# First attention's heads in pairs on halves of the array, and chunk squares added on VectorE

**Profile.** The page is one execution under the profiler, slowest core; times in us unless marked ns, Lnnn a source line. Parts: engine busy times, 40 slices in busy tenths (PEclk is TensorE's granted clock), DMA queues, the critical chain, the costliest instruction groups (busy, mean ns, idle before and its releaser), DMA issues. The chain is left out here.

```text
span 2117.3 us, 26211 instructions
## 1 busy us (share of the span) xinstructions
PE 2063.6 (97%) x9730; PEld 1305.9 (62%) x9731; DVE 570.1 (27%) x1251; ACT 402.8 (19%) x776; POOL 6.1 (0%) x23
## 2 busy tenths in 40 slices
PE   8999999999999999999999999999999999999999
PEld 7678333333343344333333777888888877888888
DVE  4634111111121121111111366220000893220001
ACT  3532221111211121122112122320000222310000
POOL 0000000000000000000000000000000000000000
PEclk9999999999999999999999999999999999999999
DMA  8254999999999998999999732524444433334420
GB/s 323 79 199 168 419 421 422 422 421 422 422 351 407 422 399 332 423 421 420 422 422 422 293 119 100 199 100 156 143 158 156 163 120 120 119 119 156 145 77 21
DMA packets 79187, 562.35 MB, mean 266 GB/s; under 512 B 9072, under 2 KB 9456, under 8 KB 11664
## 3 DMA queue, kind: packets, MB, share of 16 engines
q1 hardware_dynamic: 78208, 554.95, 65.9%
q0 software_dynamic: 912, 6.42, 0.8%
HBM read 557.14 MB, written 4.19 MB: 265 GB/s over the span
## 5 line engine op out<-in xcount | busy, mean ns | idle before, releaser
L472 PE MATMUL bank<-xn,ring 128*128 128x256 f32 x2144 | 470.2, 380 | 0.9 <-ACT B L1299 0.6
L472 PEld LDWEIGHTS bank<-xn,ring 128*128 128x128 f32 x2144 | 407.6, 190 | 61.9 <-issue 5.6
L864 PE MATMUL bank<-ring,B 128*64 128x512 f32 x1912 | 425.2, 596 | 17.3 <-DMA ring<-in_stream 15.8
L1299 ACT ACTIVATE B<-bank 128x512 f32<-128x512 f32 (+3 forms) x294 | 152.4, 530 | 1170.4 <-PE bank L472 425.9
L864 PEld LDWEIGHTS bank<-ring,B 128*64 128x64 f32 x1912 | 131.3, 137 | 289.2 <-issue 233.4
L883 PE MATMUL bank<-ring,B 128*64 128x512 f32 x928 | 205.5, 595 | 0.0
L1205 PE MATMUL bank<-B,ring 128*128 128x256 f32 x704 | 155.2, 379 | 0.0
L1205 PEld LDWEIGHTS bank<-B,ring 128*128 128x128 f32 x704 | 133.8, 190 | 18.2
L883 PEld LDWEIGHTS bank<-ring,B 128*64 128x64 f32 x928 | 64.1, 137 | 120.8 <-issue 120.8
L2077 DVE TENSOR_TENSOR B<-bank,mbias 128x512 f32<-128x512 f32 x34 | 23.5, 691 | 395.0 <-PE bank L849 349.8
L472 PE MATMUL bank<-xg,ring 128*128 128x256 f32 x416 | 100.2, 396 | 10.6 <-DMA ring<-in_stream 9.3
(11 more groups left out here) (325 smaller groups left out, 1492.8 us busy)
## 6 DMA issues: line engine op xcount, KB each, us to landing
ring<-in_stream SPq DMA_DIRECT2D x519, 1024.0 KB, 15.5
mem_kv<-ring POOLq DMA_DIRECT2D x2, 1024.0 KB, 7.2
B<-mem_kv POOLq DMA_DIRECT2D x2, 1024.0 KB, 6.7
xT<-in_x SPq DMA_DIRECT2D x1, 1024.0 KB, 5.0
ring<-in_mem SPq DMA_DIRECT2D x1, 1024.0 KB, 17.4
mem_kv<-xg POOLq DMA_DIRECT2D x1, 1024.0 KB, 4.3
xn<-in_stream SPq DMA_DIRECT2D x2, 512.0 KB, 22.0
sq<-in_stream SPq DMA_DIRECT2D x2, 512.0 KB, 20.6
```

Of the source, the lines that this page charges most:

```text
L472: mm = pe.matmul(dst[:, m, :], tile(u, m * C + k), rhs[:, k, :], start=(k == 0), stop=(k == C - 1))
L864: mm = pe.matmul(PS[4 + kind][NARROW * h:NARROW * (h + 1), :], xs[:, k % 4, NARROW * (k // 4):NARROW * (k // 4 + 1)], weights(e, j, kk, h) ...
L1299: return act.activation(out_, in_, fn, **kw)
```

**Old kernel.**

- median of 3 runs: 2119.89 us (2118.51 to 2120.28)
- profiled execution, its own time: 2119.1 us
- its span: 2117.3 us
- granted TensorE clock, mean: 0.997
- busy: PE, PEld, DVE, ACT: 97%, 62%, 27%, 19%
- HBM traffic: 265 GB/s over the span

**Task.**

```
# first block: 8 query heads of 64, 2 key heads
s = einsum('bqkgd,bskd->bkgqs', qb, k) * 64 ** -0.5
p = softmax(s)
o = einsum('bkgqs,bskd->bqkgd', p, v)

# second block, each layer: 4 heads of 256
q = rmsnorm((hn @ wq).reshape(b, t, 4, 256), q_gain)
k = rmsnorm((memn @ wk).reshape(b, m, 4, 256), k_gain)
v = (memn @ wv).reshape(b, m, 4, 256)
p = softmax(einsum('bthd,bmhd->bhtm', q, k) * 256 ** -0.5)
o = einsum('bhtm,bmhd->bthd', p, v)
```

**Patch.** The eight heads of the first attention go in four pairs. A pair is query chunk p with both key groups: its score matmuls take 64 rows of the array each, its output matmuls 64 columns each, and they alternate between the halves. Outputs of a pair go into one bank, and one copy empties it. The scores of the next pair are issued behind an odd head's transposes. VectorE adds the two 256-column chunks of the squared keys (first attention) and of the squared queries (both cross attentions), so that a sum takes two matmuls in place of four; key sums stand one head later, all in bank 5, and ScalarE takes their square root from there. The diff, less the list of semaphore names:

```diff
@@ -679,33 +680,63 @@
 
             def key_sums(l, j, bank, col):
 
-                pe.wait_ge(S["cksq_ready"], 4 * l + j + 1)
+                chunks = (0, 1) if l else (0,)
+                if l:
+                    pe.wait_ge(S["cksq_ready"], 4 * l + j + 1)
+                else:
+                    pe.wait_ge(S["cksum_ready"], j + 1)
                 for b in range(2):
-                    for c in range(2):
+                    for c in chunks:
                         mm = pe.matmul(PS[bank][:, col + b:col + b + 1],
                                        tsq[:, j % 2, c * T + b * P:c * T + (b + 1) * P],
-                                       tb("ones")[:, 0:1], start=(c == 0), stop=(c == 1))
+                                       tb("ones")[:, 0:1], start=(c == 0), stop=(c == chunks[-1]))
                 mm.then_inc(S["ksum_mm"], 1)
 
-            def fill_sum(a):
-                if 2 <= a < 6:
-                    key_sums(0, a - 2, 4 + a % 2, T)
-
-
-            def score1(a, bank):
-                pe.wait_ge(S["qn_ready"], 3)
+
+            def paired_scores(p):
+
+                if p:
+                    pe.wait_ge(S["exp_done"], 2 * p)
+                else:
+                    pe.wait_ge(S["qn_ready"], 3)
                 for b in range(2):
-                    mm = pe.matmul(bank[:, b, :], qg[:, a % 4, b * P:(b + 1) * P], kz[:, a // 4, :],
-                                   start=True, stop=True)
-                return mm
-
-            def output1(a, bank):
+                    for h in range(2):
+                        rows = slice(64 * h, 64 * (h + 1))
+                        mm = pe.matmul(two(2 + h)[:, b, :], qg[rows, p, b * P:(b + 1) * P], kz[rows, h, :],
+                                       start=True, stop=True)
+                        if b:
+                            mm.then_inc(S["score_mm"], 1)
+
+            def paired_outputs(p):
+
+                pe.wait_ge(S["pT_ready"], 2 * p + 2)
+                if p:
+                    pe.wait_ge(S["o_ready"], 2 * p)
                 for kb in range(2):
-                    mm = pe.matmul(bank[:, 0, :], vt1[:, kb, :], pT[:, a % 2, kb, :], start=(kb == 0),
-                                   stop=(kb == 1))
-                return mm
-
-            heads(0, 8, score1, output1, memory_fill, fill_sum)
+                    for h in range(2):
+                        rows = slice(64 * h, 64 * (h + 1))
+                        mm = pe.matmul(two(4)[rows, 0, :], vt1[:, kb, rows], pT[:, h, kb, :],
+                                       start=(kb == 0), stop=(kb == 1))
+                        if kb:
+                            mm.then_inc(S["o_mm"], 1)
+
+            paired_scores(0)
+            for a in range(8):
+                memory_fill(a)
+                pe.wait_ge(S["probs_ready"], a + 1)
+                if a >= 2:
+                    pe.wait_ge(S["pT_ready"], a - 1)
+                for kb in range(2):
+                    for b in range(2):
+                        mm = pe.transpose(two(6 + a % 2)[:, kb, b * P:(b + 1) * P],
+                                          prob[:, a % 2, b, kb * P:(kb + 1) * P], tb("ident"))
+                mm.then_inc(S["pT_mm"], 1)
+                if a % 2 and a < 7:
+                    paired_scores(a // 2 + 1)
+                if 3 <= a < 7:
+                    key_sums(0, a - 3, 5, 2 * (a - 3))
+                if a % 2:
+                    paired_outputs(a // 2)
             LRU, ATT = (4, 5, 6, 7), (0, 1, 2, 3)
             pe.wait_ge(S["ck_raw"], 4)
             pe.wait_ge(S["ostd_ready"], 1)
@@ -1170,12 +1201,11 @@
 
             def head_sum(p, bank):
 
-                pe.wait_ge(S["cqsq_ready"], p + 1)
+                pe.wait_ge(S["cqsum_ready"], p + 1)
                 for b in range(2):
                     at = T + 2 * (p % 4) + b
-                    for c in range(2):
-                        mm = pe.matmul(bank[:, at:at + 1], tsq[:, p % 2, c * T + b * P:c * T + (b + 1) * P],
-                                       tb("ones")[:, 0:1], start=(c == 0), stop=(c == 1))
+                    mm = pe.matmul(bank[:, at:at + 1], tsq[:, p % 2, b * P:(b + 1) * P],
+                                   tb("ones")[:, 0:1], start=True, stop=True)
                 mm.then_inc(S["cqstat_mm"], 1)
 
             def ffn(l):
@@ -1426,10 +1456,6 @@
                     last = f(kst[l][:, 2 * j + c, :], two(bank)[:, c, :], ACT.Identity, scale=V(f"ckg{l}", c))
                 last.then_inc(S["ck_raw"], 1)
 
-            def key_sum(j, bank):
-                act.wait_ge(S["ksum_mm"], j + 1)
-                chain.mark(f(ksum[:, 2 * j:2 * j + 2], PS[bank][:, T:T + 2], ACT.Copy))
-
             def group_deviation(g, bank):
                 act.wait_ge(S["ostat_mm"], 2 - g)
                 f(std[:, T * g:T * (g + 1)], bank[:, 0:T], ACT.Sqrt, scale=1.0 / 512, bias=V("eps5"))\
@@ -1445,12 +1471,9 @@
                     f(sq[:, 4:8, :], xc[:, :, :], ACT.Square).then_inc(S["osq_ready"], 1)
                 if a == 6:
                     group_deviation(1, PS[1])
-                    chain.settle()
-                    f(ksum[:, 0:8], ksum[:, 0:8], ACT.Sqrt, scale=1.0 / T, bias=V("eps6")).then_inc(S["kstd_ready"], 1)
-
-            def fill_sum(a):
-                if 2 <= a < 6:
-                    key_sum(a - 2, 4 + a % 2)
+                if a == 7:
+                    act.wait_ge(S["ksum_mm"], 4)
+                    f(ksum[:, 0:8], PS[5][:, 0:8], ACT.Sqrt, scale=1.0 / T, bias=V("eps6")).then_inc(S["kstd_ready"], 1)
 
             for i in range(2):
                 copy_values(0, i, i)
@@ -1459,10 +1482,33 @@
             act.wait_ge(S["m_ready"], 2)
             f(gtmp[:, :, :], gtmp[:, :, :], ACT.Sigmoid, scale=2.0 * float(np.sqrt(2.0 / np.pi)))\
                 .then_inc(S["mult_ready"], 1)
-            heads(0, 8, 0.125, lambda a: two(2 + a % 2),
-                  lambda a, bank: f(at1[64 * (a // 4):64 * (a // 4) + 64, a % 4, :],
-                                    bank[64 * (a // 4):64 * (a // 4) + 64, 0, :], ACT.Copy),
-                  memory_fill, fill_sum)
+
+            def paired_exps(a):
+
+                act.wait_ge(S["nmax_ready"], a + 1)
+                if a >= 2:
+                    act.wait_ge(S["pT_mm"], a - 1)
+                    act.wait_ge(S["probs_ready"], a - 1)
+                for b in range(2):
+                    e_ = f(prob[:, a % 2, b, :], two(2 + a % 2)[:, b, :], ACT.Exp, scale=0.125,
+                           bias=small[:, 2 * (a % 2) + b:2 * (a % 2) + b + 1],
+                           accum_out=small[:, 4 + 2 * (a % 2) + b:5 + 2 * (a % 2) + b])
+                e_.then_inc(S["exp_done"], 1)
+
+            paired_exps(0)
+            paired_exps(1)
+            for a in range(8):
+                memory_fill(a)
+                act.wait_ge(S["pT_mm"], a + 1)
+                if a >= 2:
+                    act.wait_ge(S["o_mm"], a - 1)
+                f(pT[:, a % 2, :, :], two(6 + a % 2), ACT.Copy).then_inc(S["pT_ready"], 1)
+                if a % 2 and a < 7:
+                    paired_exps(a + 1)
+                    paired_exps(a + 2)
+                if a % 2:
+                    act.wait_ge(S["o_mm"], a + 1)
+                    f(at1[:, a // 2, :], two(4)[:, 0, :], ACT.Copy).then_inc(S["o_ready"], 2)
 
             act.wait_ge(S["o_ready"], 8)
             f(sq[:, 0:4, :], at1[:, :, :], ACT.Square).then_inc(S["osq_ready"], 1)
@@ -1806,7 +1852,7 @@
                     gains(n, j, gain)
                     add_squares(n, j)
 
-            def heads(first, count, scale, between=None, sparse=False):
+            def heads(first, count, scale, between=None, sparse=False, paired=False):
 
                 def maxima(a):
                     dve.wait_ge(S["score_mm"], a + 1)
@@ -1842,9 +1888,12 @@
                 for a in range(first, first + count):
                     if between:
                         between(a)
+                    if paired and a % 2 and a + 2 < first + count:
+                        maxima(a + 1)
+                        maxima(a + 2)
                     if a + 1 < first + count:
                         divide(a + 1)
-                    if a + 2 < first + count:
+                    if not paired and a + 2 < first + count:
                         maxima(a + 2)
 
             dve.wait_ge(S["x_loaded"], 48)
@@ -1941,8 +1990,15 @@
             dve.wait_ge(S["mult_ready"], 1)
             link(tt(ii[:, :, :], ii[:, :, :], th[:, :, :], ALU.mult))
 
+            def add_chunks(p, done):
+
+                tt(tsq[:, p % 2, 0:T], tsq[:, p % 2, 0:T], tsq[:, p % 2, T:2 * T], ALU.add).then_inc(done, 1)
+
             def lru_tail(a):
 
+                if 3 <= a < 7:
+                    dve.wait_ge(S["cksq_ready"], a - 2)
+                    add_chunks(a - 3, S["cksum_ready"])
                 if a < 4:
                     c = a
```

(11 more changed lines are left out.)

**Forecast.** TensorE's own order was taken to bound the kernel where the change acts. The attention's 8.4 us plus 2.6 for query sums gave 11.0 saved; the forecast was 2109.5 us, range 2106 to 2114.

**Outcome.** Run time stayed within half a per cent, down by 0.4%.

The changed kernel took 2111.54 us (median of 5, 2109.11 to 2113.47) against 2119.89 us before (2118.51 to 2120.28): 8.35 us less, a ratio of 0.996 with a 95% interval of 0.9949 to 0.9971. The profiled execution took 2109.71 us, with a span of 2107.6 us against 2117.3.

What follows compares the result with a forecast made beforehand.

Steps and rivals of the forecast that it cites:

- The gaps between key fills: First attention, three gaps between memory key fills: 6.6 us instead of 3 x 3.95 = 11.85, so 5.2 us saved.
- Heads 0 and 1: First attention, its first two heads: 1.5 us saved.
- The last heads: First attention, end of last fill to output linear: 11.6 us falls to 9.9, outputs still waiting for ScalarE; 1.7 saved.
- That halves run together: First attention: array halves work together, so a pair's scores and outputs cost 0.86 us each, half of before.
- The query sums: Each cross attention: three of four sums shrink from about 0.86 to 0.43 us, the fourth gains nothing; 1.3 a layer.
- The feared loss: Query sums: VectorE's added steps might stall TensorE at each one, part of the slower case ending near 2125 us.
- The step that failed: Behind the first attention: expert weights and all behind them shift with TensorE, since the DMA queue waits 37.8 us there.
- The strongest way to the other side: Score halves run in turn, pT wait and VectorE steps stall TensorE at pairs and query sums: near 2125 us; slower 0.04.

**Why the prediction was right in direction and range, and short in size.**

The main cause of the measured 8.35 us is the first attention, which ends 8.89 us earlier on TensorE (the output linear starts at 154.63 us in place of 163.52); with the sums of the squared queries put back to four matmuls each the kernel took 5.65 us less than before, and with those sums alone changed 2.7 less. Of the 8.89 us about 3.4 were lost again behind the attention, among the experts; 8.89 - 3.41 + 2.66 (the query sums as read from the trace) is 8.14, close to the 8.35.

**The gaps between key fills** (the matmuls for the memory keys that stand between the heads) were priced at 1.7 us behind an even head, bound by ScalarE's emptying of the one key bank, and 3.2 behind an odd one, against 3.95 each before. The trace after has 1.80, 3.35 and 1.79 (138.32 - 136.53): 6.94 us in place of 6.6, so 4.9 saved where 5.2 was forecast. What was not priced is small: where TensorE goes from full matmuls to halves and back, its weight loads idle 0.17 to 0.38 us on "issue", so a pair's scores cost 1.06 and its outputs 1.01 us, not 0.86. With full matmuls in the same order these pauses are not there. The Trainium skill, TensorEngine Tiling (Array Packing), Tiling Modes, says that changing the tiling mode drains TensorE; those short pauses agree with it.

**Heads 0 and 1** were to give 1.5 us, a term stated without working. The first key fill starts at 110.99 us in place of 112.51, 1.52 earlier. Of these, 0.22 are not of the change: VectorE was that much ahead at 87 us, in front of anything that was changed.

**The last heads** were to fall from 11.6 to 9.9 us between the end of the last fill and the output linear. They took 154.63 - 145.12 = 9.51, so 2.1 were saved where 1.7 was forecast. The outputs did wait for ScalarE's copies of the transposed probabilities, pT (0.74 us at the last pair), as said. The four key fills themselves, which the sum left at nothing, gave about 0.1 us each (6.77 us of weight loads in place of 6.88). That the attention came out near the forecast, 8.89 us for 8.4, is therefore in part luck: one term too high, two too low.

**That halves run together** rested on one row of 64x64 matmuls. It held for row halves and for column halves: with full matmuls in the same order a pair's scores took 1.62 us and its outputs 1.63, and the output linear started 3.21 us later. Still, halves are the smaller part of the gain. The same kernel without halves is 5.68 us ahead of the kernel before at that point: the larger part comes from the order, in which TensorE no longer waits for pT behind every head, and from key sums of half the matmuls. The two were not run apart. As an estimate the key sums are at most some 2.3 us of it: in the kernel before with key sums cut even further and nothing else changed the output linear started 2.28 us earlier.

**The query sums** were to give 1.3 us in each of the two cross attentions, with nothing from the last of the four. Measured 1.33 in each; the last one waits 0.71 us for VectorE's add in place of 0.25 for ScalarE and starts its successor no sooner. The feared loss through VectorE's added work did not come.

**The step that failed** is that all behind the attention shifts with TensorE. It did for 800 us: the lead was still 8.51 us at 966 us, as the experts are bound by a DMA stream (0.99 busy share from 215 to 940 us) that started that much earlier. Then the program leaves the loop over 24 experts, and TensorE stands for 4.21 us on "issue" where the kernel before stood for 0.40. The lead falls to 4.70 us; the clock granted behind the stall drops to 1.2 GHz for about 3.5 us (0.95 over 35 us, 1.00 before), and the lead falls to 3.08. Until the experts end 2.4 us of it come back; in 1.6 of these the kernel before waits longer for the DMA of its last experts (3.2 us against 1.6). 5.48 remain, so of the attention's 8.89 us about 3.4 are gone.

That loss does not come from the pairs as such. The change takes 41 instructions of TensorE away ahead of the experts (1774 to 1733 in the traces), so that many fewer stand ahead of the experts' code in TensorE's program. With 41 instructions that nobody needs put back, the stall is 0.71 us, the clock stays at 1.00, the lead is the same at the output linear and at the end of the experts (7.56 and 7.27 us), and the kernel took 2108.89 us, 9.86 less than before. With 40 instructions taken out of the kernel before (from its key sums, which then leave out part of the squares), and no pairs, the stall is there with 4.01 us, and a kernel that is 2.3 us ahead at the output linear is 0.8 us behind when the experts end and takes 2120.11 us, the same as before. In all eight profiles a DMA packet of 16 KB of the kind "instruction" starts 2.5 to 2.7 us before TensorE's first instruction behind the branch out of the loop: in the three with the short pause it starts within 0.2 us of the branch, in the five with the long one 3.4 to 3.6 us after it. The Trainium skill, Runtime: NRT & Kernel Launch, Instruction fetch mechanics, says that instructions come in blocks by DMA and that a taken branch out of the blocks at hand has to wait for a fetch; these packets agree with it. That such a packet is what TensorE waited for is still inferred, as no row names it as the releaser, and why it starts late stays open.

Behind the experts the lead rises from 5.48 to 7.01 us before any changed line is reached. There the executions differ in where the clock is low: the kernel before takes 6.25 us for 20 records of one linear unit at 1.2 GHz for part of it, the changed one 4.56, and had its low clock earlier, where TensorE would have waited for VectorE (1.3 us in the kernel before). The stretch took 161.34 us before and 159.81 after, but 161.50 in a second execution of the changed kernel, and over all eight profiles it is 159.7 to 159.8 us in four and 161.3 to 161.7 in four, with kernels of either attention in both; so these 1.5 us are of the execution and not of the change.

The strongest way to the other side, score halves one after another with new stalls at each pair, did not occur: neither is in the trace.

**What to carry to other kernels.**

When each head ends in a wait of TensorE for another engine's copy, put two heads' work between the waits before looking for a faster matmul: here the order, with cheaper key sums in it, gave 5.7 us and the halves of the array 3.2. Ahead of code with branches, the count of instructions is part of the change: look in the trace after for waits on "issue" at the branches, and compare the lead over the kernel before at several places, since a gain can be lost far from where it was made. A few instructions that nobody needs, put into a wait, can then keep the gain (7.27 us of lead at the end of the experts in place of 5.48, though they cost 1.33 at the output linear), but look whether the clock falls behind them. That the kernel is faster for it the times here do not show beyond their intervals.

**What the runs showed of the hardware that I had not expected.**

The pause of TensorE on leaving a loop was 0.4 to 0.7 us in three of the eight profiles and 4.0 to 4.2 us in five, with nothing in between, and 40 or 41 instructions more or less, some 800 us earlier, went with one or the other. A DMA packet of instructions started with the branch in the three and 3.4 us or more after it in the five. The clock followed: a granted clock of 0.90 or 0.95 over 35 us with the long pause, 1.00 with the short one. And with ten one-column matmuls put into a wait of TensorE the fill behind them ran slower, 8.73 us in place of 7.03, with the granted clock of the stretch at 0.98 in place of 1.00; that is one profile.
